# Latent attention and cross attention in one block: the first key tile ahead of the sum of squares, the memory's norm in twos

**Profiler page.** The page is one execution under the profiler, slowest core; times in us unless marked ns, Lnnn a source line. Parts: engine busy times, 40 slices in busy tenths (PEclk is TensorE's granted clock), DMA queues, the critical chain, the costliest instruction groups (busy, mean ns, idle before and its releaser), DMA issues. The chain is left out here.

```text
span 3286.9 us, 38717 instructions
## 1 busy us (share of the span) xinstructions
PE 3084.5 (94%) x15406; PEld 2442.3 (74%) x15406; DVE 1876.9 (57%) x2775; ACT 953.0 (29%) x1838; POOL 805.7 (25%) x478
## 2 busy tenths in 40 slices
PE   8999888888999999999899999998998999999888
PEld 6777777667788888888677777776676777777666
DVE  4334565543654154254578888888444267777773
ACT  3232444324211000001324333334212244444431
POOL 3221000151433233333223323232132221121101
PEclk9998999989999999999999999999999999999999
DMA  3012000010211111112211112122331110000021
GB/s 123 33 33 94 13 1 14 14 64 26 70 45 51 45 45 51 51 45 70 75 47 46 71 45 71 46 71 78 128 102 65 45 33 27 27 26 32 8 78 64
DMA packets 47739, 170.27 MB, mean 52 GB/s; under 512 B 5200, under 2 KB 5472, under 8 KB 46688
## 3 DMA queue, kind: packets, MB, share of 16 engines
q1 hardware_dynamic: 45856, 161.85, 14.5%
q0 software_dynamic: 1728, 6.29, 0.6%
HBM read 145.06 MB, written 23.07 MB: 51 GB/s over the span
## 5 line engine op out<-in xcount | busy, mean ns | idle before, releaser
L193 PE MATMUL acc<-x_hi,w_hi 128*128 128x512 f32 x2048 | 843.6, 412 | 46.8 <-POOL w_lo L188 23.4
L186 POOL CAST w_hi<-w_raw 128x1024 fp32r<-128x1024 f32 x217 | 236.7, 1091 | 2408.6 <-PE acc L195 1434.8
L194 PE MATMUL acc<-x_lo,w_hi 128*128 128x512 f32 x2048 | 820.6, 401 | 0.0
L195 PE MATMUL acc<-x_hi,w_lo 128*128 128x512 f32 x2048 | 819.9, 400 | 0.0
L188 POOL TENSOR_TENSOR w_lo<-w_raw,w_hi 128x1024 fp32r<-128x1024 f32 x217 | 544.8, 2510 | 17.3
L193 PEld LDWEIGHTS acc<-x_hi,w_hi 128*128 128x128 f32 x2048 | 391.8, 191 | 152.9 <-issue 38.8
L195 PEld LDWEIGHTS acc<-x_hi,w_lo 128*128 128x128 f32 x2048 | 391.6, 191 | 95.5
L194 PEld LDWEIGHTS acc<-x_lo,w_hi 128*128 128x128 f32 x2048 | 392.4, 192 | 90.2 <-issue 2.4
L2509 DVE SCALAR_TENSOR_TENSOR acc<-ev_upad,cols,acc 128x1024 f32<-128x1024 f32 x232 | 298.2, 1285 | 5.0
L193 PE MATMUL aux<-x_hi,w_hi 128*128 128x512 f32 x464 | 198.8, 428 | 2.2 <-POOL w_lo L188 2.2
L195 PE MATMUL aux<-x_hi,w_lo 128*128 128x512 f32 x464 | 184.3, 397 | 0.0
(11 more groups left out here) (506 smaller groups left out, 5029.4 us busy)
## 6 DMA issues: line engine op xcount, KB each, us to landing
w_raw<-in_stream SPq DMA_DIRECT2D x217, 512.0 KB, 3.4
h<-in_x SPq DMA_DIRECT2D x16, 512.0 KB, 9.8
spill_h<-h SPq DMA_DIRECT2D x8, 512.0 KB, 5.2
spill<-ev_zst SPq DMA_DIRECT2D x8, 512.0 KB, 3.0
h_even<-spill_h SPq DMA_DIRECT2D x8, 512.0 KB, 7.8
ev_zr<-spill SPq DMA_DIRECT2D x8, 512.0 KB, 3.6
spill_h<-h_even SPq DMA_DIRECT2D x8, 512.0 KB, 5.4
h<-spill_h SPq DMA_DIRECT2D x8, 512.0 KB, 4.6
```

Source lines behind the costliest of these rows:

```text
L186: pool.tensor_copy(k.w_hi[slot][:], k.w_raw[slot][:]).then_inc(k.w_split, 1)
L193: pe.matmul(out, w_hi, x_hi, start=start, stop=False)
L194: pe.matmul(out, w_hi, x_lo, start=False, stop=False)
L195: return pe.matmul(out, w_lo, x_hi, start=False, stop=stop)
```

**Timings so far.**

| what | value |
|---|---|
| time, median of 3 runs | 3289.29 us (3280.35 to 3292.79) |
| profiled execution, its own time | 3288.64 us |
| its span | 3286.9 us |
| TensorE matmul busy | 3084.5 us, 94% |
| VectorE, ScalarE, GpSimd busy | 57%, 29%, 25% |
| last projection matmul ends, barrier over | 648.0 us, 656.1 us |
| GpSimd busy from 659.9 to 679.4 us | 15.28 of 19.5 us |
| first query tile's last matmul ends | about 701.1 us |

**Task.**

```python
h = h + jnp.concatenate([o_gla, o_mla], axis=-1) @ w_out[l]

hn = rms_norm(h, norm_xa[l])
mn = rms_norm(mem, norm_mem[l])
xq = rms_norm((hn @ xa_w_q[l]).reshape(b, s, XA_HEADS, XA_HEAD_DIM), xa_q_norm[l])
xkv = (mn @ xa_w_kv[l]).reshape(b, mem.shape[1], 2, XA_HEADS, XA_HEAD_DIM)
xk = rms_norm(xkv[:, :, 0], xa_k_norm[l])
xv = xkv[:, :, 1]
sc = jnp.einsum('bqhd,bkhd->bhqk', xq, xk) * (XA_HEAD_DIM ** -0.5)
p = jax.nn.softmax(sc, axis=-1)
xo = jnp.einsum('bhqk,bkhd->bqhd', p, xv)
h = h + xo.reshape(b, s, XA_HEADS * XA_HEAD_DIM) @ xa_w_o[l]
```

**Change tried.**

`block_cross` becomes `cross_programs`, which returns its programs for TensorE, ScalarE and VectorE; `block_mla` runs them at the end of its own programs, and the stream's loads and splits run through. The barrier between the two, and a table load of ScalarE behind it, are no longer there. The matmuls that sum the squares are issued behind the first key tile; that tile waits for the last addition to `h` and for the memory's norm, tile by tile (`settled`). The memory's norm is placed over the projection's rows by a table, up to two tiles for a row.

```diff
+def cross_programs(k, settled):
...
             for i in range(KD):
+                if kind == "k" and j == 0:
+                    settled(pe, i)
                 mm = product3(pe, out, ...)
             mm.then_inc(k.lin_done, 1)
...
-            norm.on_tensor(pe)
...
         for kind, j in XA_ORDER:      # k0 k1 k2 k3 q0 v0 q1 v1 q2 v2 v3 q3
             if kind == "q":
                 query_tile(j)
                 if j == 0:
                     key_sum()
             else:
                 memory_tile(kind, j)
+                if kind == "k" and j == 0:
+                    norm.on_tensor(pe)
...
     def on_scalar(act):
-            norm.on_scalar(act)
+        norm.root_of(act)
+        for j in range(KD):
+            norm.high(act, j)
...
 def block_mla(k):
...
+    MEM_AT = ((), (), (0,), (1, 2), (3, 4), (5, 6), (7,), ())
+    ca, cb = STREAM["xa_kv"][0], STREAM["xa_q"][1]
+
+    def settled(pe, q):
+        if q == 0:
+            pe.wait_ge(s["added"], 2 * KD)
+            pe.wait_ge(mem_norm.root, 2 * mem_norm.u + 2)
+        pe.wait_ge(mem_norm.ready[0], mem_norm.ready[1] + q + 1)
+    cross_tensor, cross_scalar, cross_vector = cross_programs(k, settled)
...
-            stream_loads(k, sp, wb, wb + 2)
+            stream_loads(k, sp, wb, cb + 2)
...
-            stream_splits(k, pool, wa + 1, wb + 1)
+            stream_splits(k, pool, wa + 1, cb + 1)
...
+            cross_tensor(pe)
...
             for j in range(KD):
                 act.wait_ge(s["added"], KD + j + 1)
                 squares.square(act, j, k.h[:, j, :])
-                if j >= 2:
-                    mem_norm.high(act, j - 2)
-            mem_norm.high(act, KD - 2)
-            mem_norm.high(act, KD - 1)
+                for m in MEM_AT[j]:
+                    mem_norm.high(act, m)
+            cross_scalar(act)
...
                 if i == 2:
                     mem_norm.wait_root(dve)
-                if i >= 2:
-                    mem_norm.scale(dve, i - 2)
-                if i >= 3:
-                    mem_norm.low(dve, i - 3)
+                for m in MEM_AT[i]:
+                    mem_norm.scale(dve, m)
+                    if m:
+                        mem_norm.low(dve, m - 1)
+                if i == KD - 2:
+                    mem_norm.low(dve, KD - 1)
             squares.add(dve, KD - 1)
-            for j in range(KD - 3, KD):
-                if j >= KD - 2:
-                    mem_norm.scale(dve, j)
-                mem_norm.low(dve, j)
...
+            cross_vector(dve)
     k.release()
```

More of the change, by code:

```diff
@@ L922, in masked_scores, with slot_of, wait_tile, on_tensor @@
     return pe.matmul(out[:, own], ident, mask, start=False, stop=True)
+def cross_programs(k, settled):
+    a, b = STREAM["xa_q"]
+    ma, mb = STREAM["xa_kv"]
+    x_hi, x_lo, kk, v_f = k.x_hi, k.x_lo, k.xk, k.xv_f
+    q = k.at("xa_qs", 80, [P, XA_HEADS, SEQ])
+    sc = k.at("xa_scratch", 80, [P, 6, SEQ])
+    norm = Norm(k, k.h, COLS["norm_xa"], x_hi, x_lo, [sc[:, i, :] for i in range(5)], sc[:, 5, :], early=k.squares)
+    pr = k.at("xa_p", 64, [P, 2, XA_HEADS * MEM])
+    pT = k.at("xa_pT", 72, [P, 2, SEQ])
+    v = k.at("xa_v", 96, [P, 2, XA_HEADS * P])
+    sq2 = k.at("xa_sq", 104, [P, 2, SEQ])
+    rs = k.at("xa_rs", 124, [P, SEQ])
+    krs = k.at("xa_krs", 128, [P, SEQ])
+    ksq = k.at("xa_ksq", 132, [P, SEQ])
+    st = k.at("xa_st", 136, [P, 32])
+    acc, aux = k.acc, k.aux
+    scale = XA_HD ** -0.5
+    at_of = {tile: ma + n for n, tile in enumerate(XA_ORDER)}
+    def slot_of(j):
+        return j % 2
+    def wait_tile(eng, kind, j):
+        eng.wait_ge(k.lin_done, at_of[kind, j] + 1)
+    names = ("q_squared q_total q_root q_chain v_turned v_copied v_kept k_kept k_squared k_total k_root k_normed q_normed scores maxed exped "
+             "normed turned copied done split_hi split_lo").split()
+    s = {n: k.own(f"x_{n}") for n in names}
+    def on_tensor(pe):
+        def memory_tile(kind, j):
+            n = at_of[kind, j]
+            out = acc[:, 1, j * MEM:(j + 1) * MEM] if kind == "k" else aux[:, SEQ + j * MEM:SEQ + (j + 1) * MEM]
+            pe.wait_ge(k.w_split, n * 2 + 2)
+            for i in range(KD):
+                if kind == "k" and j == 0:
+                    settled(pe, i)
+                mm = product3(pe, out, k.w_hi[n % 2][:, i * P:(i + 1) * P], k.w_lo[n % 2][:, i * P:(i + 1) * P],
+                              k.mem_hi[:, i, :], k.mem_lo[:, i, :], i == 0, i == KD - 1)
+            mm.then_inc(k.lin_done, 1)
+        def query_tile(j):
+            n = at_of["q", j]
+            pe.wait_ge(k.w_split, n * 2 + 2)
+            if j == 1:
+                pe.wait_ge(s["k_kept"], 1)
+            elif j >= 2:
+                pe.wait_ge(s["q_normed"], j - 1)
+            for c in (0, HALF):
+                for i in range(KD):
+                    if j == 0 and c == 0:
+                        pe.wait_ge(norm.ready[0], norm.ready[1] + i + 1)
+                    mm = product3(pe, acc[:, slot_of(j), c:c + HALF], k.w_hi[n % 2][:, i * P:(i + 1) * P], k.w_lo[n % 2][:, i * P:(i + 1) * P],
+                                  x_hi[:, i, c:c + HALF], x_lo[:, i, c:c + HALF], i == 0, i == KD - 1)
+            mm.then_inc(k.lin_done, 1)
+        def head_sum(j):
+            pe.wait_ge(s["q_squared"], j + 1)
+            if j:
+                pe.wait_ge(s["q_root"], 2 * j)
+            else:
+                pe.wait_ge(s["k_root"], 1)
+            for c in (0, HALF):
+                mm = pe.matmul(aux[:, c:c + HALF], k.ones, sq2[:, j % 2, c:c + HALF], start=True, stop=True)
+            mm.then_inc(s["q_total"], 1)
+        def key_sum():
+            pe.wait_ge(s["k_squared"], 1)
+            pe.wait_ge(norm.root, 2 * norm.u + 2)
+            for c in (0, HALF):
+                mm = pe.matmul(aux[:, c:c + HALF], k.ones, ksq[:, c:c + HALF], start=True, stop=True)
+            mm.then_inc(s["k_total"], 1)
+        def turn_values():
+            pe.wait_ge(s["v_kept"], 1)
+            for m in range(2):
+                for h in range(XA_HEADS):
+                    mm = pe.transpose(aux[:, SEQ + m * HALF + h * P:SEQ + m * HALF + (h + 1) * P], v_f[:, h, m * P:(m + 1) * P], k.ident)
+            mm.then_inc(s["v_turned"], 1)
+        for kind, j in XA_ORDER:
+            if kind == "q":
+                query_tile(j)
+                if j == 0:
+                    key_sum()
+            else:
+                memory_tile(kind, j)
+                if kind == "k" and j == 0:
+                    norm.on_tensor(pe)
+                if kind == "v" and j != 2:
+                    head_sum(min(j, 2))
+        turn_values()
+        head_sum(XA_HEADS - 1)
+        pe.wait_ge(s["k_normed"], 1)
+        def scores(t):
+            if t >= 2:
+                pe.wait_ge(s["exped"], 4 * (t - 1))
+            for h in range(XA_HEADS):
+                if t == 0:
+                    pe.wait_ge(s["q_normed"], h + 1)
+                mm = pe.matmul(acc[:, t % 2, h * MEM:(h + 1) * MEM], q[:, h, t * P:(t + 1) * P], kk[:, h, :], start=True, stop=True)
+            mm.then_inc(s["scores"], 1)
+        scores(0)
+        scores(1)
+        pe.wait_ge(s["v_copied"], 1)
+        for t in range(TT):
+            pe.wait_ge(s["normed"], t + 1)
+            if t:
+                pe.wait_ge(s["copied"], t)
+            for m in range(2):
+                for h in range(XA_HEADS):
+                    at = m * HALF + h * P
+                    mm = pe.transpose(aux[:, at:at + P], pr[:, t % 2, h * MEM + m * P:h * MEM + (m + 1) * P], k.ident)
+            mm.then_inc(s["turned"], 1)
+            if t + 2 < TT:
+                scores(t + 2)
+            pe.wait_ge(s["copied"], t + 1)
+            if t >= 2:
+                pe.wait_ge(s["split_lo"], t - 1)
+            for h in range(XA_HEADS):
+                for m in range(2):
+                    mm = pe.matmul(aux[:, SEQ + (t % 2) * HALF + h * P:SEQ + (t % 2) * HALF + (h + 1) * P],
+                                   v[:, m, h * P:(h + 1) * P], pT[:, t % 2, m * HALF + h * P:m * HALF + (h + 1) * P], start=m == 0, stop=m == 1)
+            mm.then_inc(s["done"], 1)
+    def on_scalar(act):
+        norm.root_of(act)
+        for j in range(KD):
+            norm.high(act, j)
+        wait_tile(act, "k", XA_HEADS - 1)
+        act.activation(kk[:].rearrange("p h c -> p (h c)"), acc[:, 1, :], ACT.Copy).then_inc(s["k_kept"], 1)
+        act.wait_ge(s["k_kept"], 1)
+        act.activation(ksq[:], kk[:].rearrange("p h c -> p (h c)"), ACT.Square).then_inc(s["k_squared"], 1)
+        act.wait_ge(s["k_total"], 1)
+        act.activation(krs[:], aux[:, 0:SEQ], ACT.Ln, scale=1.0 / XA_HD, bias=k.eps[:, 0:1]).then_inc(s["k_root"], 1)
+        act.wait_ge(s["k_root"], 1)
+        act.activation(krs[:], krs[:], ACT.Exp, scale=-0.5).then_inc(s["k_root"], 1)
+        for j in range(XA_HEADS):
+            wait_tile(act, "q", j)
+            if j >= 2:
+                act.wait_ge(s["q_total"], j - 1)
```

(176 more changed lines are left out.)

**Estimate beforehand.** TensorE was taken to bound the kernel as a whole, but VectorE's norm of the residual where the change acts. 4.2 + 2.8 = 7.0 us out of 3289.3 gave 3282 us, between 3275 and 3289.

**After the run.** The kernel needs nearly the same time, 0.36% less.

| | before | with the change |
|---|---|---|
| median, 18 runs each | 3283.72 us (3279.12 to 3292.79) | 3270.73 us (3266.72 to 3284.81) |
| ratio, 95% interval | | 0.9964 (0.9956 to 0.9973) |
| profiled execution, its time; its span | 3288.64; 3286.9 us | 3268.24; 3266.5 us |

The ratio is 11.8 us less (8.9 to 14.5), worked out on 3283.7; the medians themselves are 13.0 us apart. The stretches of the traces show where the time went.

A forecast was written before the change was run, and what follows sets the result against it.

The forecast's parts named there:

- account of the stretch: From output projection to first query tile: scaling 4.2 us earlier and 2.8 us off the residual's norm, 7.0 us together.
- TensorE would go on at full clock: After the output projection: first key tile from 649.3 to about 652.2, then four sum matmuls in about 1.9 us, not 3.75.
- VectorE's last addition to the sum of squares would end 5.7 us behind the projection: Before the residual's norm: addition begins about 650.4, may be held some 2 us by GpSimd's weight split, ends at 653.7 (estimate).
- VectorE would start to scale the residual 4.2 us earlier: Start of the residual's norm: sum done at 655.6, root and exponential 2.3 us, scaling near 657.9 instead of 662.17.
- three of the eight tiles of the residual's norm would meet weight splits instead of four: VectorE's residual norm: a tile takes 5.25 us beside splits, 2.5 us without; one tile fewer meets them, 2.8 us gained.
- the base of the sum: Whole kernel: the time before the change, taken as 3289.3 us, from which the 7.0 us were subtracted.
- the term put at nothing: Rest of the cross attention, the queries above all: follows unchanged and only earlier, with no further gain counted.

The follow-up runs named there:

- fresh set: The whole change, unchanged, timed afresh in five rounds against the kernel before: 3270.83 us against 3281.71, ratio 0.9972 (0.9960 to 0.9984).

**Why the time came out below the predicted range.**

The main cause of the shorter time is the stretch from the last projection matmul to the end of the first query tile: 52.9 us before, 45.7 us with the change, 7.2 us less by the traces (6.6 us at the least, over all pairs of traces). The runs gave 11.8 us less by their ratio (8.9 to 14.5) and, in a fresh set, 9.2 us (5.2 to 13.1). The prediction said 7.0 us less, at 3282 us and not under 3275; 3270.7 us were measured. Its account of the stretch held, and its account of the time around it did not.

In the stretch:

- That TensorE would go on at full clock into cross attention's first key tile and then into the matmuls that sum the squares: right. The sum took 2.0 us against 3.75, behind an idle time of 1.35 us instead of 8.1. With the sum put back ahead of the key tile in the merged block, TensorE idled 5.7 us and the four matmuls took 3.78 us again.
- That VectorE's last addition to the sum of squares would end 5.7 us behind the projection, held by GpSimd's split of a weight tile into its high and low halves: right, 5.7 us. With that split held back, the last two additions took 2.55 instead of 4.55 us.
- That VectorE would start to scale the residual 4.2 us earlier against the projection's end: right, 14.16 us became 10.05.
- That three of the eight tiles of the residual's norm would meet weight splits instead of four, for 2.8 us: right, 30.8 us became 28.1. With five splits beside it the norm took 33.8 us. The Trainium skill (SBUF — State Buffer, "SBUF: two separate sides") says that VectorE and GpSimd share a port pair that one instruction holds to its end, and that a VectorE operation with two inputs from SBUF needs it against a GpSimd operation that reads SBUF. The trace agrees: the subtraction for the low half took 1.22 us alone and 3.36 us beside a split, while the addition of a projection row, which takes one input from PSUM, took 1.22 us beside GpSimd's cast.

By parts of the change, the order of key tile and sum gave 4.35 us of the stretch, the memory's norm at up to two tiles for a row 1.7 us, and the merge of the two blocks by itself 1.15 us.

Two steps failed, both outside the stretch. The first is the base of the sum: it began at 3289.3 us, a median of three runs, and over 18 runs the kernel before has 3283.7. That is 5.6 of the 11.3 us by which the prediction missed, and no term for it was in the range. The second is the term put at nothing: "the rest of the cross attention, the queries above all, follows unchanged and only earlier". The medians are 13.0 us apart, so nearly 6 us were gained outside the stretch (4.6 us by the ratio, 2.0 in the fresh set). In the trace of the change beside the first of before, cross attention behind the first query tile took 105.0 us instead of 107.4, and all that follows 2476.0 instead of 2478.5, with the same instructions. The first goes with the granted clock, 0.98 against 0.95. In what follows, 30 us of the same work had a granted clock of 1.00 instead of 0.94 and put what lies behind them 1.5 us ahead. The forecast treated the time outside the rearranged stretch as a constant.

How much of this belongs to the change stays open. The same code in a third trace of the kernel before took 105.0 and 2482.1 us, and in a second trace of the change 107.4 and 2483.0 us; so these stages can be long or short in either kernel. But two of three traces of the change show 2476.0 us for all that follows cross attention, and none of three of before is under 2478.5. Nor is it one odd execution: 15 of 18 executions with the change, and 10 of 12 in the fresh set, are below every one of before's in their set. The first set's interval, 8.9 to 14.5 us, leaves out 7.2 us; the fresh set's doesn't. That an earlier start of the later stages changes where TensorE's clock falls in them is possible, and so is an effect of the merge itself: with the blocks merged but the order and the memory's norm as before, the stretch was only 1.15 us shorter, yet what follows cross attention took 2476.3 us and the median was 4.6 us less, with an interval from nothing to 9 us. No run isolated either.

**What to carry to other kernels.**

Where an engine waits at a seam between two stages, look for work whose inputs are already there and put it into the wait: here a 3 us key tile in TensorE's wait also kept its clock up for the sum behind it and let a weight split finish before VectorE's norm began. Price a seam by what runs beside VectorE there: here one more weight split on GpSimd made VectorE's norm about 2.8 us longer. For a gain of a few tenths of a per cent compare the changed stretch in the traces as well as the medians, take the base from more than three runs, and trace both kernels several times before a difference in unchanged stages is put down to the change.

**What the runs showed of the hardware.**

A GpSimd weight split (a cast of 1.0 us and a subtraction of 2.4 us alone) cost VectorE's norm about 2.8 us: with three, four and five splits beside it the norm took 28.1, 30.8 and 33.8 us. Idle times of 1.36 and 1.35 us left TensorE's granted clock at 1.00; behind 5.7 us of idle time four matmuls took 3.78 us instead of 2.0, at a granted clock of 0.50. Between executions, stages of unchanged code took 105 to 107.4 us at a granted clock of 0.98 to 0.95, and 2476 to 2483 us with a granted clock that differed at single places, 0.94 against 1.00 in one stretch of 30 us.
